# x and the first weight chunk loaded in alternating pieces, half a down product moved in each FFN, the latents' turn moved between key units

## What was changed

x is loaded in two halves (four of eight row blocks each), and by turns with them the 16 tiles of the first chunk that are used, in two pieces of eight; the first chunk's gate and up tiles are stored alternately, so a piece serves both. The chunk's other eight tiles, which hold nothing, are no longer loaded. ScalarE and VectorE split x and this chunk half by half; the second chunk is split in two pieces, the third in two pieces around the first activation. The sine with its two table loads moves into the first FFN, behind the high part of its fifth chunk. In every FFN the second half of unit 19's down product moves from before the last gate and up to behind it, so that weight slot is released there; in three FFNs (all but ffn1_1) the last chunk's high part has a buffer of its own, and in ffn1_1 its split comes behind the last activation. The last four chunks of each FFN are no longer in the loop. In the MLA mixer the query latents are turned between the first and the second key unit.

```diff
--- before.py
+++ after.py
@@ -131,6 +131,8 @@
 X_AT = {n: i * KD for i, n in enumerate(["ffn1_0", "ffn2_0", "ffn1_1", "mix_1", "ffn2_1", "mix2"])}
 
 FFNS = ["ffn1_0", "ffn2_0", "ffn1_1", "ffn2_1"]
+
+APART = [n for n in FFNS if n != "ffn1_1"]
 
 
 def held_tiles(n):
@@ -307,7 +309,8 @@
 
         def high_of(n):
 
-            return high_first if any(n == PLAN[name] for name in FIRST) else high[:, n % HIGH, :]
+            aside = [PLAN[name] for name in FIRST] + [PLAN[name] + FFC for name in APART]
+            return high_first if n in aside else high[:, n % HIGH, :]
 
         def sums_bank(name):
 
@@ -331,7 +334,9 @@
 
 
 
-        par_in, x_in, p_in, pos_in = sem("par_in"), sem("x_in"), sem("p_in"), sem("pos_in")
+        par_in, p_in, pos_in = sem("par_in"), sem("p_in"), sem("pos_in")
+        x_in, piece_in, piece_high, piece_low = (
+            [sem("x_in_first"), sem("x_in_second")], sem("piece_in"), sem("piece_high"), sem("piece_low"))
         slot_in = [sem(f"slot_in{j}") for j in range(RING)]
         ring_free = sem("ring_free")
         moe_in = [sem(f"moe_in{j}") for j in range(MOE_FIRST)]
@@ -420,8 +425,11 @@
         def _(sp):
             sp.dma_start(params[:], par).then_inc(par_in, 16)
             sp.dma_start(posi, pos).then_inc(pos_in, 16)
-            sp.dma_start(h[:], xT).then_inc(x_in, 16)
-            for j in range(RING):
+            for i in range(2):
+                ks, tiles = slice(4 * i, 4 * i + 4), slice(i * KD * P, (i + 1) * KD * P)
+                sp.dma_start(h[:, ks, :], xT[:, ks, :]).then_inc(x_in[i], 16)
+                sp.dma_start(ring[:, 0, tiles], weights[0][:, tiles]).then_inc(slot_in[0] if i else piece_in, 16)
+            for j in range(1, RING):
                 sp.dma_start(ring[:, j, :], weights[j]).then_inc(slot_in[j], 16)
             sp.dma_start(pin[:], pT).then_inc(p_in, 16)
             whole = N_CHUNKS // RING
@@ -606,9 +614,9 @@
 
                 base, gu0, f = PLAN[name], GU[name], FFNS.index(name)
 
-                def product(bank, slot, part, k, inc=None):
-
-                    w_hi, w_lo = split_tile(slot, part * KD + k)
+                def product(bank, slot, part, k, inc=None, by_k=False):
+
+                    w_hi, w_lo = split_tile(slot, 2 * k + part if by_k else part * KD + k)
                     mm(bank[:, :].rearrange("p (a t) -> p a t", a=2), w_hi, x_parts[:, :, k, :], k == 0, False)
                     mm(bank[:, 0:T], w_lo, x_hi[:, k, :], False, k == KD - 1, inc)
 
@@ -621,32 +629,49 @@
 
                     for k in range(KD):
                         pe.wait_ge(x_low, X_AT[name] + k + 1)
+                        if k == KD // 2 and name == "ffn1_0":
+                            split_in(name, 0)
                         if k == KD - 1:
                             late_norm_sums(name)
                         for part, bank in enumerate((GATE[0], UP[0])):
-                            product(bank, slot, part, k, gu_ready if part and k == KD - 1 else None)
-
-                def down(slot, par, start, stop):
-                    for m in range(KD):
+                            product(bank, slot, part, k, gu_ready if part and k == KD - 1 else None, by_k=True)
+
+                def down(slot, par, start, stop, ms=range(KD)):
+                    for m in ms:
                         inc = (acc_ready if m % 2 else None) if stop else (ring_free if m == KD - 1 else None)
                         three(OUTB[m // 2][:, (m % 2) * T:(m % 2 + 1) * T], split_tile(slot, 2 * KD + m),
                               (act_hi[:, par, :], act_lo[:, par, :]), start and m % 2 == 0, stop, inc)
 
                 chunks0 = SPLIT_AT[name]
-                split_in(name, 0)
+                if name == "ffn1_0":
+                    pe.wait_ge(piece_low, 1)
+                else:
+                    split_in(name, 0)
                 first_gate_up(base)
                 owed[0] += 1
-                split_in(name, 1)
+                if name == "ffn1_0":
+                    pe.wait_ge(piece_low, 2)
+                else:
+                    split_in(name, 1)
                 gate_up(base + 1, 1)
+                if name == "ffn1_0":
+                    split_in(name, 1)
                 pe.wait_ge(act_parts, gu0 + 1)
                 down(base + 1, 0, True, False)
-                with pe.Fori(0, (FFC - 2) // RING) as r:
+                with pe.Fori(0, (FFC - 2) // RING - 1) as r:
                     for j in range(RING):
                         c = 2 + j
                         pe.wait_ge(low_in, r * RING + (chunks0 + c))
                         gate_up(base + c, c % 2)
                         pe.wait_ge(act_parts, r * RING + (gu0 + c))
                         down(base + c, (c - 1) % 2, False, False)
+                for c in range(FFC - RING, FFC):
+                    split_in(name, c)
+                    gate_up(base + c, c % 2)
+                    if c == FFC - 1:
+                        down(base + c - 1, c % 2, False, False, range(KD // 2, KD))
+                    pe.wait_ge(act_parts, gu0 + c)
+                    down(base + c, (c - 1) % 2, False, False, range(KD // 2 if c == FFC - 2 else KD))
                 split_in(name, FFC)
                 pe.wait_ge(act_parts, gu0 + FFC)
                 down(base + FFC, (FFC - 1) % 2, False, True)
@@ -795,12 +820,12 @@
 
             pe.wait_ge(tp_free, 1)
             chunk_in(PLAN["mla_k"])
-            for i in range(2):
-                token_units("mla_k", PLAN["mla_k"], i, 4, 2, 512)
-            owed[0] += 1
+            token_units("mla_k", PLAN["mla_k"], 0, 4, 2, 512)
             pe.wait_ge(lin_free, LIN["mla_in"] + 4)
             for i in range(2):
                 turn(1 + i, lambda j, c: q_lat[:, c, (2 * i + j) * P:(2 * i + j + 1) * P], P)
+            token_units("mla_k", PLAN["mla_k"], 1, 4, 2, 512)
+            owed[0] += 1
 
             def turn_heads(which, first):
 
@@ -1461,7 +1486,7 @@
 
             def pair_ready(name, i):
                 if name == "ffn1_0":
-                    return x_in, 16
+                    return x_in[i // 2], 16
                 at, count = updates(name)
                 return at, count(i)
 
@@ -1474,9 +1499,11 @@
                     x_high_pair(name, i)
                     square_pair(i)
 
-            def dense_ffn(name, follower=None):
+            def dense_ffn(name, follower=None, between=None, third=None):
                 base = PLAN[name]
                 root(name, D)
+                if third:
+                    third(0)
 
                 nc.scalar.preload_act_table_set("silu_and_others")
 
@@ -1485,9 +1512,13 @@
                     nc.scalar.activation(expg[:, b, :], gate_r[:, b, :], ACT.Silu).then_inc(sig_ready, 1)
 
                 silu_part(0, 0)
+                if third:
+                    third(1)
                 for j in range(RING):
                     if j:
                         high_part(base + 2 + j)
+                    if j == 2 and between:
+                        between()
                     silu_part(1 + j, (1 + j) % 2)
                 with act_e.Fori(1, (FFC - 2) // RING) as r:
                     for j in range(RING):
@@ -1495,8 +1526,11 @@
                         silu_part(1 + j, (1 + j) % 2, r * RING)
                 if follower:
                     first_high_part(follower)
-                high_part(base + FFC)
+                if name in APART:
+                    high_part(base + FFC, wait=False)
                 silu_part(FFC - 1, (FFC - 1) % 2)
+                if name not in APART:
+                    high_part(base + FFC)
 
             def attention(first):
                 for i in range(H + 5):
@@ -1543,21 +1577,36 @@
                 square_pair(3)
                 nc.scalar.preload_act_table_set("natural_log")
 
+            nc.scalar.preload_act_table_set("natural_log")
             act_e.wait_ge(par_in, 16)
             act_e.wait_ge(consts, 1)
 
-
-            for i in range(KD // 2):
-                x_high_pair("ffn1_0", i)
-            act_e.wait_ge(rope_arg, 1)
-            nc.scalar.activation(trig[:, 0:2, :, :], trig[:, 0:2, :, :], ACT.Sin).then_inc(rope_sin, 1)
-            nc.scalar.preload_act_table_set("natural_log")
+            def piece_high_part(n, lo, hi, ready, done):
+
+                act_e.wait_ge(ready, 16)
+                cols = slice(lo * P, hi * P)
+                nc.scalar.activation(high_of(n)[:, cols], ring[:, n, cols], ACT.Copy).then_inc(done, 1)
+
+            for i in range(2):
+                for pair in (2 * i, 2 * i + 1):
+                    x_high_pair("ffn1_0", pair)
+                piece_high_part(0, i * KD, (i + 1) * KD, slot_in[0] if i else piece_in, first_high if i else piece_high)
             for i in range(KD // 2):
                 square_pair(i)
-            first_high_part("ffn1_0")
-            for c in range(1, 3):
-                high_part(PLAN["ffn1_0"] + c, wait=False)
-            dense_ffn("ffn1_0")
```

(70 more changed lines are left out.)

## What the kernel has to compute

```python
def rms_norm(x, g):
    xf = x.astype(jnp.float32)
    y = xf * lax.rsqrt(jnp.mean(xf * xf, axis=-1, keepdims=True) + EPS)
    return (y * g.astype(jnp.float32)).astype(x.dtype)

def swiglu(x, w_in, w_out):
    gate, up = jnp.split(x @ w_in, 2, axis=-1)
    return (jax.nn.silu(gate) * up) @ w_out
...
    h = x
    for i in range(DEPTH):                 # DEPTH = 2, D_MODEL = 1024, D_FF = 2816, SEQ = 256
        h = h + FFN_HALF * swiglu(rms_norm(h, g_ffn1[i]), ffn1_w_in[i], ffn1_w_out[i])
        hn = rms_norm(h, g_mix[i])
        j = i // N_MIXERS
        if i % N_MIXERS == 0:
            h = h + mla_mixer(hn, positions, ...)   # latents: q rank 512, kv rank 256
        else:
            h = h + fox_mixer(hn, ...)
        h = h + FFN_HALF * swiglu(rms_norm(h, g_ffn2[i]), ffn2_w_in[i], ffn2_w_out[i])
        gate = jax.nn.sigmoid(rms_norm(h, g_ple[i]) @ ple_w_gate[i])
        h = h + gate * (p[i] @ ple_w_proj[i])
    return h
```

```python
    z = hn @ w_in
    c_q = z[..., :MLA_Q_RANK]
    c_kv = z[..., MLA_Q_RANK:MLA_Q_RANK + MLA_KV_RANK]
    ...
    q = (rms_norm(c_q, g_q_lat) @ w_uq).reshape(b, s, MLA_HEADS, MLA_NOPE + MLA_ROPE)
    kv = (rms_norm(c_kv, g_kv_lat) @ w_ukv).reshape(b, s, MLA_HEADS, MLA_NOPE + MLA_V)
```

## Baseline

| what | us |
|---|---|
| time, median of 3 runs (lowest to highest) | 1784.39 (1783.86 to 1785.9) |
| the profiled execution's own time, and its span | 1788.24, 1786.5 |
| TensorE busy (share of the span) | 1652.4 (92%) |
| VectorE busy | 991.9 (56%) |
| ScalarE busy | 607.3 (34%) |
| first matmul of the first FFN starts at | 22.89 |
| the four FFNs' longest wait for the last activation | 1.1 |
| chain that ended last: matmuls of L516; loads of the experts | 66%; 17% of the span |

### One profiled run, no edit

How to read it: one execution, slowest core, us unless ns; L and a number is a source line. 1 busy time by engine, 2 the same in 40 slices (tenths; PEclk the granted TensorE clock), 3 DMA queues, 4 the chain that set the end, 5 groups by cost and what they waited for, 6 DMA issues and landing times.

```text
span 1786.5 us, 26162 instructions
## 1 busy us (share of the span) xinstructions
PE 1652.4 (92%) x10528; PEld 1316.8 (74%) x10528; DVE 991.9 (56%) x1643; ACT 607.3 (34%) x777; POOL 22.6 (1%) x50
## 2 busy tenths in 40 slices
PE   4999999999999999999999999999989788778876
PEld 4999858899988999888989998899854344333432
DVE  5787656577766777875478775678331111111112
ACT  5334344433335433465443434553421000000001
POOL 2000000200000000000000000000000000000000
PEclk9999999999999999999999999999989999999998
DMA  6545541455454555543254555332689999999994
GB/s 243 190 176 184 204 177 72 145 194 191 176 212 176 182 195 188 197 157 142 77 207 176 183 197 187 130 110 78 254 346 421 421 422 422 422 422 422 422 422 176
DMA packets 47792, 416.06 MB, mean 233 GB/s; under 512 B 5456, under 2 KB 5488, under 8 KB 5744
## 3 DMA queue, kind: packets, MB, share of 16 engines
q1 hardware_dynamic: 47664, 415.13, 59.7%
q10 hardware_dynamic: 64, 0.03, 0.0%
HBM read 414.06 MB, written 1.05 MB: 232 GB/s over the span
## 4 chain that ended last, share of the span: by engine, by line
PE 73%; DMA 18%; DVE 4%; ACT 3%; issue 1%; SPq 0%; DVEq 0%; ACTq 0%
PE bank L516 66%; DMA sb_moe_ring<-experts 17%; PE bank L1179 6%; DVE sb_ring_lo L1909 1%; DMA sb_ring<-weights 1%; ACT sb_high L1445 1%; PE bank L677 1%; PE bank L774 0%; DMA sb_h<-xT 0%; ACT sb_high_first L1445 0%; SPq L457 0%; ACT sb_x_parts L1456 0%; PE bank L695 0%; DVE sb_x_parts L1938 0%; DVE sb_lnv L1945 0%
## 5 line engine op out<-in xcount | busy, mean ns | idle before, releaser
L516 PE MATMUL bank<-sb_x_parts,sb_high 128*128 128x512 f32 (+1 forms) x1792 | 564.3, 372 | 1.8 <-DVE sb_ring_lo L1909 1.8
L516 PE MATMUL bank<-sb_x_parts,sb_ring_lo 128*128 128x256 f32 x1632 | 460.8, 282 | 0.0
L1909 DVE TENSOR_TENSOR sb_ring_lo<-sb_ring,sb_high 128x2304 fp32r<-128x2304 f32 (+3 forms) x186 | 356.1, 1915 | 130.4 <-ACT sb_high L1445 130.3
L516 PEld LDWEIGHTS bank<-sb_x_parts,sb_high 128*128 128x128 f32 x1792 | 323.3, 189 | 61.8 <-DVE sb_ring_lo L1909 2.0
L1445 ACT ACTIVATE sb_high<-sb_ring 128x3072 fp32r<-128x3072 f32 (+1 forms) x105 | 284.3, 2709 | 153.2 <-PE bank L516 125.9
L516 PEld LDWEIGHTS bank<-sb_x_parts,sb_ring_lo 128*128 128x128 f32 x1632 | 310.0, 190 | 0.2
L516 PE MATMUL bank<-sb_act_hi,sb_high 128*128 128x256 f32 x704 | 198.2, 282 | 3.7 <-DVE sb_act_lo L1984 3.7
L516 PE MATMUL bank<-sb_act_hi,sb_ring_lo 128*128 128x256 f32 x704 | 197.8, 281 | 0.0
L516 PE MATMUL bank<-sb_act_lo,sb_high 128*128 128x256 f32 x704 | 197.2, 280 | 0.0
L1179 PE MATMUL bank<-sb_moe_ring,sb_act 128*32 128x512 f32 x512 | 132.8, 667 | 44.9 <-DMA sb_moe_ring<-experts 44.4
L1485 ACT ACTIVATE sb_expg<-sb_gate_r 128x256 f32<-128x256 f32 x88 | 36.8, 418 | 346.5 <-DVE sb_gate_r L1970 346.4
(11 more groups left out here) (357 smaller groups left out, 1882.2 us busy)
## 6 DMA issues: line engine op xcount, KB each, us to landing
sb_ring<-weights SPq DMA_DIRECT2D x134, 1536.0 KB, 6.4
sb_moe_ring<-experts SPq DMA_DIRECT2D x187, 1024.0 KB, 21.5
sb_qk<-experts SPq DMA_DIRECT2D x4, 1024.0 KB, 15.1
sb_h<-xT SPq DMA_DIRECT2D x1, 1024.0 KB, 7.2
sb_oT<-experts SPq DMA_DIRECT2D x1, 1024.0 KB, 14.3
outT<-sb_hn SPq DMA_DIRECT2D x1, 1024.0 KB, 3.9
sb_pin<-pT SPq DMA_DIRECT2D x1, 512.0 KB, 20.8
sb_params<-par SPq DMA_DIRECT2D x1, 389.5 KB, 3.3
```

Of the source, the lines that this page charges most:

```text
L516: ins = nc.tensor.matmul(o, l, r, start=start, stop=stop, skip_group_check=True)
L1909: return V.tensor_tensor(ring_lo[:, n % RING, cols], ring[:, n % RING, cols], high_of(n)[:, cols].bitcast(F32), ALU.subtract)
```

## Measured

The kernel needs nearly the same time, 0.36% less.

| | us |
|---|---|
| before, median of 6 runs | 1785.56 (1783.86 to 1786.93) |
| after, median of 6 runs | 1778.39 (1776.63 to 1782.06) |
| ratio after / before | 0.9964, 95% interval 0.9951 to 0.9977 |
| span of the profiled execution, before and after | 1786.5, 1780.3 |

The change makes the kernel about 6 to 7 us faster, where 15.5 was forecast. In a second set of runs it came to 0.9943 (0.9927 to 0.996), 1777.08 against 1786.63 us; the two intervals overlap, and both lie short of the forecast's 0.991.

The account below looks back on a forecast made before the run. TensorE was taken to bound the kernel where the change acts, so time saved in front reaches the end whole: 11.9 + 3.1 + 0.5 = 15.5 us, giving 1769 us, range 1764 to 1775.

Parts of the forecast that it names:

- the opening: Before TensorE's first matmul: sine, squares and tables leave the serial line, the rest is halved; 12.4 us earlier, net 11.9.
- the FFN ends: Last gate and up to last down product: half a product more covers VectorE's work; 2.7 plus 0.4 us, together 3.1.
- the latents: Copies of the turned query latents, 1.47 us in TensorE's path, now covered by a key unit; counted as 0.5 us.
- half of x: Opening's first load: half of x lands near 6.7 us, an estimate from 7.18 us for the whole, part of it latency.
- the third chunk: Opening: its split now comes barely in time, so 0.5 us is taken off the 12.4 us.
- The strongest way to the other side: Later weight slot release at FFN ends and split third chunk open some 20 us of waits, 1789 us; slower 0.02.

## Afterwards

### Why the prediction was wrong: one wait was covered by uncovering another

**What moves the time.** The opening is the main cause: x and the first chunk are loaded and split in halves, and ScalarE's tables, sine and squares no longer stand in front of the first matmul. With the opening alone changed the kernel took 1779.82 us against 1786.63 (ratio 0.996, 0.9946 to 0.9973), as good as the whole change within the intervals; with the FFN ends alone changed it took 1787.64 (ratio 1.0002, 0.9992 to 1.0013), no gain. TensorE's first matmul comes at 12.11 us instead of 22.89, and of that some 6 us are due to ScalarE's order (first table loaded early, sine and squares behind the first chunk's high part: alone on the kernel before, first matmul at 17.05, time 1780.53 us, ratio 0.9966) and the rest to loading and splitting in halves.

**The forecast: 15.5 us, 11.9 by the opening, 3.1 by the FFN ends, 0.5 by the latents.** The term for the FFN ends (half of unit 19's down product moved behind the last gate and up) failed in its mechanism, that for the opening in its size; that for the latents (turned between the two key units) came out near its size.

**The FFN ends (forecast 3.1 us, measured none).** The prediction said that half a down product behind the last gate and up covers the wait for the last activation, and it does: these waits, 0.9 to 1.1 us in each of four FFNs, are gone. It did not ask what the same half had covered where it stood. There, between the gates and ups of units 20 and 21, VectorE reduces and scales unit 20's gate and then finishes the last six tiles of chunk 21's low part. In the kernel before, in that same place (VectorE in time, with start and duration):

```profile
198.80 0.69 DVE L1968 TENSOR_REDUCE sb_gate_r<-bank 128x256 f32<-128x512 f32 x1 [0.22 <-PE bank L516]
199.53 0.42 DVE L1970 TENSOR_TENSOR sb_gate_r<-sb_gate_r,sb_rstd 128x256 f32<-128x256 f32 x1
199.87 0.95 DVE L1909 TENSOR_TENSOR sb_ring_lo<-sb_ring,sb_high 128x768 fp32r<-128x768 f32 x1
```

From 198.80 to 200.82 it is 2.0 us. A whole down product is 24 matmuls 0.118 us apart, 2.8 us, and covers that; half of one is 1.4 us and does not, and the 0.6 us that are left are, with the hand-over between the engines, the new wait that the trace shows at the first FFN's end after the change:

```profile
191.63 0.50 PE L524 MATMUL bank<-sb_x_parts,sb_high 128*128 128x512 f32 x1 [0.69 <-DVE sb_ring_lo L1958]
```

So 2.8 us of matmuls had 2.1 us to cover on one side, with 0.7 to spare, and the other side lacked 0.9. With only a quarter moved (two tiles of eight, 0.7 us) both sides are nearly covered: TensorE then waits 0 us for the low part and 0.2 us for the activation in three FFNs, where four tiles cost 0.7 us and none cost 0.9. The whole kernel took 1776.81 us that way, which the timing cannot tell from the 1777.08 of the whole change. In ffn1_1, where 0.4 us was to be won, nothing is: there the last chunk's low part, now behind the activation, makes TensorE wait 1.2 us in one profile and 0.5 in another, on top of the 0.7, where it waited 1.1 before. With the FFN ends alone changed, all of TensorE's waits from 20 to 1130 us but the opening's add up to 7.2 us, against 7.0 before: 3.7 us for the last activations are gone, and 3.3 us for low parts and 0.8 us for x's parts have come.

**The opening (forecast 11.9 us, 9.5 in the profile).** Two things. First, half of x was taken to land at 6.7 us, from the 7.18 us that the whole took; it landed at 7.99 in the first profile, at 8.77 in the second (7.04 us after its issue at 1.73). TensorE therefore began at 12.11 and 12.90, not at 10.5: of the 1.6 us in the first profile 1.3 are the landing, and the rest are the copies and splits with their hand-overs. The memory traffic of the opening shows that the halves did not come at the rate of the whole. The windows of the kernel before, then of the one after (us, TensorE's busy time, granted clock, DMA share, GB/s):

```profile
3.00:4.00 1.00, 0.00 (x0) 1.00 0.94 314
4.00:5.00 1.00, 0.00 (x0) 1.00 0.86 360
5.00:6.00 1.00, 0.00 (x0) 1.00 0.88 336
6.00:7.00 1.00, 0.00 (x0) 1.00 1.33 393
```

```profile
3.00:4.00 1.00, 0.00 (x0) 1.00 1.01 257
4.00:5.00 1.00, 0.00 (x0) 1.00 0.66 164
5.00:6.00 1.00, 0.00 (x0) 1.00 0.61 180
6.00:7.00 1.00, 0.00 (x0) 1.00 0.82 266
```

From 3 to 7 us 164 to 266 GB/s move, against 314 to 393 before. The mean of these four microseconds is 206 to 227 GB/s in all four profiles with halves and 282 to 351 in the three with x loaded whole; a half landed 6.2 to 7.1 us after its issue, the whole 7.2 to 7.4. What makes the smaller loads slower was not tried: their size, their alternation with the pieces of the chunk, or both. The Trainium skill ("DMA: Bandwidth & Descriptors", Anatomy of one DMA) splits a load on GpSimd's path into a fixed part of about 2.0 us and a part by its bytes. If that held for these loads of SyncE, an estimate for half of x would be 1.73 + 2.0 + 5.18 / 2 = 6.3 us; this trace disagrees, with 7.99. Second, 0.5 us was set aside for the third chunk. In the first FFN TensorE meets a wait of 0.38 us for the first activation (at 27.50) and shorter ones at 30.75 and 39.45 for the third and fourth chunks' low parts, and all in all it needs 190.3 us from the first matmul to the first residual add, against 189.0 before: 1.3 us. The start at half pace, told below, lasted 5.9 us in both of these profiles and has no part in the difference. Net, the first FFN's residual add comes 9.5 us earlier (202.44 against 211.94) in one profile and 8.8 in the other.

**The latents (forecast 0.5 us, measured 0.8 in the traces).** From the latent's squares to the first heads' turn it took 252.14 - 236.89 = 15.25 us before and 241.83 - 227.39 = 14.44 after, and the other kernels with the moved turn and without it give the same to 0.01 us. The kernel before waits here twice:

```profile
PE bank L516 <- ACT sb_oT L1589: 1.3, 1, 1.3
PE bank L516 <- DVE sb_attn L2196: 0.6, 1, 0.6
```

The wait of 1.3 us for the turned copies is gone; instead of the 0.6 us for the scaled latents TensorE waits 1.2. No run had this change alone, so its share of the kernel's time is not measured.

**The strongest way to the other side**, that weight slots released later and a third chunk split too late would open new waits of some 20 us, exists but is small: 1.3 us in the first FFN, and 0.4 to 1.4 us of waits for x's parts behind ring loads that took 7.63 to 8.25 us. These last waits stand in all three profiles of kernels with four tiles moved and in none of the other four. Whether the moved tiles bring them or chance does is not shown: these loads took longer than their likes in the other kernels (about 6.4 us), and were not issued later.

**The sum by what was measured** is 9.5 to 8.8 for the opening, 0 for the FFN ends and 0.8 for the latents, 9.6 to 10.3 us. The medians of the two sets of runs give 7.2 and 9.6, and the profiled spans 6.2 and 7.6. What lies between is not settled: the traces put it in granted clock and load times, most of it behind the first mixer, and these change from execution to execution of one kernel (times of this one: 1776.13 to 1782.06 us), in the kernel before too (1783.17 to 1789.98).

### What to carry to other kernels

Work that is moved to cover one wait was perhaps covering another where it stood: before moving it, look at what the other engines do in that stretch of the trace, and move only what is spare (here 0.7 us of 2.8, not 1.4). In an opening, first ask what on the serial line nobody needs yet, a table load, a sine, sums of squares: here that alone took 5.8 of 10.8 us off the first matmul and some 6 us off the kernel, with a few lines and no smaller loads. Don't take much off the time of the first load because its bytes are halved: here half of x landed 6.2 to 7.1 us after its issue, and the whole 7.2 to 7.4.

### What the runs showed of the hardware

- TensorE's first matmuls, after it stood idle from the start, run at half pace for a time that differs between executions. In the first FFN's first unit the pairs (512 and 256 columns) stand 0.64 us apart, that is 1.2 columns per ns, and then 0.35 us, that is 2.2. The slow stretch (pairs more than 0.4 us apart) lasts 5.9 us in the kernel before and 4.0 with the FFN ends alone, which have the same opening; with the opening of the change it lasts 5.9, 5.7 and 5.9 us in three profiles and 3.2 in the fourth; with ScalarE's order alone it is 3.1. From the first matmul to the first residual add the kernel before takes 189.0 us and the one with ScalarE's order alone 187.7: these 1.3 us are more than the 0.5 us that the prediction counted for the latents. The granted clock of the page reads 1.00 in this stretch all the same, while 1.2 columns per ns is the pace of the lower of the clock's two levels, 1.2 GHz. The Trainium skill ("TensorE: Matmul & The Clock Gate", Part 1) says of that start that its length varies between runs of one kernel. These traces agree, with 3.2 to 5.9 us for one opening.

```profile
12.11:17.80 5.69, 5.69 (x18) 1.00 1.00 425
17.80:20.00 2.20, 2.20 (x14) 1.00 1.04 441
```

(windows of the kernel after: 18 matmuls in 5.69 us, then 14 in 2.20, both at a granted clock of 1.00.)

- One ring load of 1.5 MB, issued at the same point of the program, took 6.49 us in the kernel before, 8.13 in one execution after, and 6.41 with two tiles moved. Where it stands on the chain, that alone is 1.6 us. Another took 7.63 us in the second profile after and 8.25 with the FFN ends alone.
